# A hybrid S5 / RG-LRU block with a mixture of experts: the first block squares a coming token tile one unit early, tiles 2 and 3 have their own buffer, unused rows are zeroed there, and the expert loop ends one turn earlier

## The chip, the cores and the metric

The kernel runs on one core of a Trainium2 chip. The metric is the device time of one execution in microseconds (us). The engines are named PE (TensorE), DVE (VectorE), ACT (ScalarE), POOL (GpSimd) and SP (SyncE, which here only issues transfers). Each engine executes its own list of instructions in order and waits on semaphores.

## The reference

For 2048 tokens of width 1024 (float32), with one layer:

```
h = rms_norm(x) ;  proj = h @ w_in            # 1024 x 4608: [s5 in | lru x | lru gate | gate_a | gate_b]
y_a = glu(gelu(S5 scan of proj[s5])) ;  y_b = (gated linear recurrence of conv4(proj[lru x]) * gelu(proj[lru gate])) @ w_lru_out
x = x + (sigmoid(gate_a) * y_a + sigmoid(gate_b) * y_b) @ w_o
x = x + MoE(rms_norm(x))                      # top 1 of 4 groups, then top 2 of 8 experts; 32 experts, 1024 -> 512 -> 1024
out = rms_norm(x)
```

## The kernel before

The program is a row of blocks with a barrier between them: `front` (norm, input projection, RG-LRU, constants of the S5 scan), `scan_and_project`, `mix_branches`, `project_and_route`, `place_tokens`, `run_experts`, `combine_and_norm`. Every matrix product is done as three matmuls of rounded parts (`matmul3`: high x high, high x low, low x high), so each weight block is split by ACT (high, L117) and DVE (low, L124) before PE can use it. The change touches `front`, `place_tokens` and `run_experts`.

**`front`.** The tokens are cut into 4 quarters of 512 tokens, the channels into 8 blocks of 128. A unit k (0 to 31) is one channel block of one quarter. In each unit PE makes the column blocks X, G, GA, GB and, in the first four units of a quarter, U: 24 matmuls of 128x512 each. The weight blocks come through a ring of three slots (`WeightRing`): SP loads block j once DVE has split block j-3, ACT and DVE split it, PE uses it. In unit k the DVE splits the blocks that PE uses from GB of this unit (index j0+3) on to GA of the next.

The normed and transposed tokens h of a quarter must stand before its first unit. Quarter 0 (token tiles 0 to 3, 128 tokens each) is prepared ahead of the units. The tiles of the next quarter are prepared during the units, one tile t = `next_tile(k)` in two units. A tile's steps are: load into one of two buffers `xin[:, t % 2]` (SP, L257), sum of squares (ACT `square`, L468), reciprocal root (POOL `root_mean`, L580 and L584), scaling in place (DVE `norm`, L682), transposition in two halves (PE `turn`, L380), gain (DVE `take`, L690), and split into high and low (`take_high` L475, `take_low` L696). In an even unit k the ACT squares tile t after `take_x`, the POOL computes the root at the head of the unit, the DVE norms after `head(k)`, and the PE turns the first half between GA and GB. The second half is turned in unit k+1 after G.

What stands around this in each engine's order: DVE runs per unit `split_gates` (L705, L706), `constants` (the S5 constants, in some units), `tail(k-1)` (the scan of the unit before, L756 to L769), `split_low(j0+3)`, `head(k)` (the convolution, L735 to L749), and then the further splits. ACT runs `take_x`, `take_g`, two gates, and then `decays(k)` (L509 to L525), `take_u` and one more split. POOL runs `gate_input(k)` (L589) and, from unit 7 on, `table(k)`, a long row of small multiplications. PE runs the S5 constants (`constants`, L409 to L435) between X and G; some of them wait for a DVE copy (`take_w`, L868) at the head of the same unit.

Ahead of the units the POOL also issues the loads of the small parameters: four rows of `conv_w` (L649), four vectors (L652), then lambda (L655), `s5_log_dt` (L657, two transfers with single elements broadcast over 64 partitions), B and C (L661, L664). SP issues there tiles 0 and 1, three ring blocks, tiles 2 and 3 (each after the buffer is free), the gate weights, three further ring blocks and tile 4.

**`run_experts`.** `place_tokens` sorts the 4096 assignments into tiles of 128 slots, 47 tiles in this run of at most 64. PE's loop runs once for each tile t: `gate(t+1)`, `turn_a(t)`, `up(t+1)`, `turn_x(t+2)`, `down(t)`. So in the last turn it also makes gate and up of a tile that does not exist. The first tile of an expert also has ACT and DVE split that expert's down weights after `turn_a` (L1978, L2048). SP writes zeros into the slot rows of the tiles that are not used (L1870), between the weight loads of experts 3 and 4.

Of the kernel before, what the change touches and what calls it, by code (L numbers as in the profile page):

```python
# [15 lines left out]
P = 128  # L16
# [115 lines left out]
def front(nc, d, ident, ring, hold):  # L132


    with ExitStack() as cx:
# [13 lines left out]
        next_tile = lambda k: 4 * (quarter(k) + 1) + channel(k) // 2 if quarter(k) + 1 < QUARTERS else None  # L149

# [83 lines left out]
        INPUTS = 16 * 11  # L234
        STORES = 2 * CBS
        (DT, ZR, ZI, ER, CO, SI, RA, RB, MR, MI, WR, WI, X1, X2, X3, X4) = range(16)
# [12 lines left out]
        with nc.Block() as block:  # L249

            @block.sync
            def _(sp):

                def load_x(t):
                    if t >= 2:
                        sp.wait_ge(turned, 2 * (t - 1))
                    sp.dma_start(xin[:, t % 2, :], d["x"][0, t * P:(t + 1) * P, :]).then_inc(x_in[t % 2], 16)  # L257
# [76 lines left out]
                for k in range(UNITS):  # L334
# [12 lines left out]
                    constants(k)  # L347
                    if k == UNITS - 2:
# [14 lines left out]
                sp.wait_ge(y_sent, 32 * UNITS)  # L363

            @block.tensor
            def _(pe):

                def turn(i):
# [9 lines left out]
                    for k in range(HALF):  # L378
                        at_ = (half * HALF + k) * P
                        last = nc.tensor.transpose(out[:, k, :], xin[:, t % 2, at_:at_ + P], ident[:, :])  # L380
# [79 lines left out]
            def _(act):  # L460

                def square(t):
# [5 lines left out]
                    nc.scalar.activation(sq[:, :], xin[:, t % 2, :], ACT.Square, accum_out=ss[:, t % 2:t % 2 + 1]).then_inc(squared, 1)  # L468
# [66 lines left out]
                for t in range(4):  # L535
                    square(t)
                    if t >= 1:
                        take_high(2 * t - 2)
                        take_high(2 * t - 1)
                    if t >= 1:  # L540
                        split_high(t - 1)
                take_high(6)
                take_high(7)
                act.wait_ge(lam_steps, 1)
                nc.scalar.activation(pt[:, 1, :], pt[:, 0, :], ACT.Exp, scale=-1.0).then_inc(lam_exp, 1)
                for k in range(UNITS):
# [17 lines left out]
                    split_high(j0 + RING + 3)  # L564
                    decays(k)
# [5 lines left out]
            def _(pool):  # L571
# [36 lines left out]
                def table(k):  # L608
# [13 lines left out]
                    if n == 0:  # L622
                        if b:
                            pool.wait_ge(stored, 16 * (STORES + 3 * b))
                        step(nc.gpsimd.memset(tab[:, 0, :, 0:1], 1.0))
# [19 lines left out]
                root_mean(0)  # L645
                root_mean(1)
# [1613 lines left out]
```

## Time and profile before

| | us |
|---|---|
| median of 3 runs (lowest, highest) | 2821.27 (2818.90, 2831.93) |
| the profiled execution | 2818.38 |
| its span | 2816.4 |
| PE busy in the span | 2451.8 (87%) |
| DVE busy | 1626.4 (58%) |
| ACT busy | 1191.2 (42%) |
| mean granted clock of PE | 0.937 |

The span is what the trace covers; some 2 us of the execution lie around it. `front` takes about the first 955 us, the experts those from about 1763 to 2718, `combine_and_norm` the last 98. A line of the timeline gives start, duration, engine, source line and operation, and in brackets how long the engine sat idle just before and who released it. PEclk is the granted clock: 1.00 is 2.4 GHz and 0.50 is 1.2 GHz.

### The profile page before, as it was taken

The numbers are of one execution on the slowest core, as the hardware profiler recorded it, in microseconds if no ns is written. First come the engines' busy times: TensorE is split into PE (matmuls) and PEld (weight loads), VectorE is DVE, ScalarE is ACT, GpSimd is POOL, SyncE is SP. The second block draws the span as 40 slices with busy tenths as digits, with TensorE's granted clock in tenths as the row PEclk, the third lists the DMA queues.
The fourth block names the chain that finished last, engine by engine and source line by source line (L and its number), as shares of the span: only waits on it lengthen the run. The fifth ranks groups of instructions, "written<-read, shape, count | busy, mean of one in ns | idle before, by whom it ended". The sixth has DMA issues, their size and how long they took to land. (4 is left out here: it accounts for less than half of the span.)

```text
span 2816.4 us, 33947 instructions
## 1 busy us (share of the span) xinstructions
PE 2451.8 (87%) x11070; PEld 1989.5 (71%) x11071; DVE 1626.4 (58%) x1856; ACT 1191.2 (42%) x1268; POOL 376.8 (13%) x591
## 2 busy tenths in 40 slices
PE   5999999999999789879887995799999899998850
PEld 4877777877778667767666884678887678786640
DVE  5668657767755555546662214643546765656746
ACT  4566455555555422122211110543445655546622
POOL 3032305131500000000000000100000000100024
PEclk9999999999999899989998996899999999999975
DMA  7474464556465788969976664495667876778749
GB/s 126 145 174 121 127 172 133 162 143 165 130 167 155 218 236 266 273 194 271 293 230 216 198 200 186 174 347 217 225 222 275 330 289 238 280 280 329 288 185 367
DMA packets 493995, 615.82 MB, mean 219 GB/s; under 512 B 52048, under 2 KB 323408, under 8 KB 492368
## 3 DMA queue, kind: packets, MB, share of 16 engines
q1 hardware_dynamic: 451456, 456.51, 52.8%
q10 hardware_dynamic: 30048, 114.83, 10.3%
q0 software_dynamic: 12400, 43.32, 4.7%
q8 instruction: 51, 0.84, 0.1%
q14 instruction: 40, 0.33, 0.0%
HBM read 470.26 MB, written 144.32 MB: 218 GB/s over the span
## 5 line engine op out<-in xcount | busy, mean ns | idle before, releaser
L74 PE MATMUL a_ps<-h_hi,ring_hi 128*128 128x512 f32 x1152 | 460.4, 400 | 4.0 <-DVE h_lo L696 3.7
L76 PE MATMUL a_ps<-h_hi,ring_lo 128*128 128x512 f32 x1152 | 454.9, 395 | 0.0
L75 PE MATMUL a_ps<-h_lo,ring_hi 128*128 128x512 f32 x1152 | 454.6, 395 | 0.0
L124 DVE TENSOR_TENSOR ring_lo<-ring_raw,ring_hi 128x1024 fp32r<-128x1024 f32 x208 | 255.5, 1231 | 254.5 <-ACT ring_hi L117 254.5
L2048 DVE TENSOR_TENSOR w_in_lo<-w_in_raw,w_in_hi 128x2048 fp32r<-128x2048 f32 x128 | 287.5, 2289 | 57.0 <-ACT w_in_hi L1978 57.0
L117 ACT CAST ring_hi<-ring_raw 128x1024 fp32r<-128x1024 f32 x208 | 217.2, 1044 | 210.3 <-PE s_ps_b L76 159.2
L74 PEld LDWEIGHTS a_ps<-h_hi,ring_hi 128*128 128x128 f32 x1152 | 220.7, 192 | 53.7 <-DVE h_lo L696 4.1
L1978 ACT CAST w_in_hi<-w_in_raw 128x2048 fp32r<-128x2048 f32 x128 | 237.5, 1906 | 45.9 <-PEq L1600 27.6
L76 PEld LDWEIGHTS a_ps<-h_hi,ring_lo 128*128 128x128 f32 x1152 | 219.9, 191 | 47.8
L75 PEld LDWEIGHTS a_ps<-h_lo,ring_hi 128*128 128x128 f32 x1152 | 220.4, 191 | 45.6
L74 PE MATMUL e_ps_g<-w_in_hi,e_xt_hi 128*128 (+1 forms) x384 | 161.6, 421 | 54.2 <-DVE w_in_lo L2048 42.5
L1992 ACT CAST e_xt_hi<-e_ps_t 128x1024 fp32r<-128x1024 f32 x48 | 48.7, 1015 | 266.9 <-issue 168.7
L75 PE MATMUL e_ps_g<-w_in_lo,e_xt_hi 128*128 (+1 forms) x384 | 158.3, 412 | 0.0
L76 PE MATMUL e_ps_g<-w_in_hi,e_xt_lo 128*128 (+1 forms) x384 | 157.9, 411 | 0.0
L74 PE MATMUL e_ps_u<-w_in_hi,e_xt_hi 128*128 (+1 forms) x384 | 155.9, 406 | 0.0
L74 PE MATMUL e_ps_y<-w_down_hi,e_at_hi 128*128 128x512 f32 x376 | 152.6, 406 | 0.2
L2048 DVE TENSOR_TENSOR w_down_lo<-w_down_raw,w_down_hi 128x2048 fp32r<-128x2048 f32 x64 | 143.6, 2286 | 14.9 <-ACT w_down_hi L1978 14.9
L75 PE MATMUL e_ps_u<-w_in_lo,e_xt_hi 128*128 (+1 forms) x384 | 151.6, 395 | 0.0
L76 PE MATMUL e_ps_u<-w_in_hi,e_xt_lo 128*128 (+1 forms) x384 | 151.5, 395 | 0.0
L76 PE MATMUL e_ps_y<-w_down_hi,e_at_lo 128*128 128x512 f32 x376 | 148.7, 396 | 0.0
L75 PE MATMUL e_ps_y<-w_down_lo,e_at_hi 128*128 128x512 f32 x376 | 148.5, 395 | 0.0
L74 PEld LDWEIGHTS e_ps_g<-w_in_hi,e_xt_hi 128*128 128x128 f32 x384 | 76.2, 198 | 85.1 <-issue 65.3
(383 smaller groups left out, 4644.9 us busy)
## 6 DMA issues: line engine op xcount, KB each, us to landing
ring_raw<-in_w_in_dram SPq DMA_DIRECT2D x144, 512.0 KB, 4.1
w_in_raw<-in_expert_w_gate_dram SPq DMA_DIRECT2D x32, 2048.0 KB, 8.2
w_in_raw<-in_expert_w_up_dram SPq DMA_DIRECT2D x32, 2048.0 KB, 12.8
w_down_raw<-in_expert_w_down_dram ACTq DMA_DIRECT2D x31, 2048.0 KB, 13.2
y_slots<-e_y ACTq DMA_DIRECT2D x47, 512.0 KB, 5.5
ring_raw<-in_w_lru_out_dram SPq DMA_DIRECT2D x32, 512.0 KB, 5.8
ring_raw<-in_w_s_out_dram SPq DMA_DIRECT2D x32, 512.0 KB, 5.8
p_mix<-mix_t SPq DMA_DIRECT2D x32, 512.0 KB, 5.3
```

The source lines that it names most:

```text
L74: nc.tensor.matmul(out, l_hi, r_hi, start=start, stop=False)
L75: nc.tensor.matmul(out, l_hi, r_lo, start=False, stop=False)
L76: return nc.tensor.matmul(out, l_lo, r_hi, start=False, stop=stop)
L117: self.nc.scalar.copy(self.hi[:, slot, :, :], self.raw[:, slot, :, :]).then_inc(self.high, 1)
L124: self.nc.vector.tensor_tensor(self.lo[:, slot, :, :], self.raw[:, slot, :, :], self.hi[:, slot, :, :].bitcast(F32), ALU.subtract).then_in ...
L1978: nc.scalar.copy(hi[:, cols], raw[:, cols]).then_inc(done, 1)
L1992: nc.scalar.copy(xt_hi[:, :, :], ps_t[:, :, :]).then_inc(x_hi, 1)
L2048: tt_(lo[:, cols], raw[:, cols], hi[:, cols].bitcast(F32), ALU.subtract).then_inc(done, 1)
```

## The change

- Tiles 2 and 3 are loaded into `tab`, a table buffer that is free until unit 7. Their loads wait only for tiles 0 and 1 to have landed.
- For tiles 4 and later except tile 4 itself, `square` moves from the even unit k to the end of unit k-1, ahead of `decays(k-1)`; `root_mean` moves to unit k-1 ahead of `gate_input(k-1)`; `norm` moves to the head of unit k on DVE. Tile 4 keeps `square` and `root_mean` in unit 0, and its `norm` moves ahead of `head(0)`.
- The order ahead of the units changes: all four `root_mean` stand before the POOL's parameter loads; DVE takes the tiles first and splits ring blocks 1 and 2 at the end; ACT likewise.
- In units 4 to 20 SP writes zeros to two tiles of slot rows in each (tiles 32 to 64, 33 in all, in runs of 128 elements). The loop of zero writes in `run_experts` goes, with its buffer, its two small steps in `place_tokens` (L1733, L1734) and the POOL's memset (L1881).
- PE's loop over the expert tiles and the POOL's gathers end one turn earlier; the last tile has only `turn_a` and `down`.

```
+        coming_tile = lambda k: next_tile(k + 1) if k % 2 == 1 and k + 1 < UNITS else None
+        FIRST_FILLED = 2 * SEQ // P
+        x_at = lambda t: tab[:, t - 2, :, :].rearrange("p q m -> p (q m)") if t in (2, 3) else xin[:, t % 2, :]
...
                 def load_x(t):
-                    if t >= 2:
+                    if t in (2, 3):
+                        sp.wait_ge(x_in[t % 2], 16)
+                    elif t >= 4:
                         sp.wait_ge(turned, 2 * (t - 1))
...
+                def fill_slots(k):
+                    for t in range(FIRST_FILLED + 2 * (k - 4), FIRST_FILLED + 2 * (k - 3)) if k >= 4 else ():
+                        if t <= MAX_TILES:
+                            sp.dma_start(d["y_slots"][t * P:(t + 1) * P, :].rearrange("p (a d) -> p a d", d=P),
+                                         none[:, :].unsqueeze(1).to_broadcast([P, D_MODEL // P, P])).then_inc(filled, 16)
...
                     constants(k)
+                    fill_slots(k)
...
@@ scalar, ahead of the units
-                for t in range(4):
-                    square(t)
-                    if t >= 1:
-                        take_high(2 * t - 2)
-                        take_high(2 * t - 1)
-                    if t >= 1:
-                        split_high(t - 1)
-                take_high(6)
-                take_high(7)
+                square(0)
+                square(1)
+                take_high(0)
+                take_high(1)
+                split_high(0)
+                square(2)
+                take_high(2)
+                take_high(3)
+                square(3)
+                for i in range(4, 8):
+                    take_high(i)
+                split_high(1)
+                split_high(2)
...
@@ scalar, unit k
-                    if t is not None:
-                        if k % 2 == 0:
-                            square(t)
-                        else:
-                            take_high(2 * t)
+                    if k == 0:
+                        square(t)
+                    if t is not None and k % 2 == 1:
+                        take_high(2 * t)
...
                     split_high(j0 + RING + 3)
+                    if coming_tile(k) is not None:
+                        square(coming_tile(k))
                     decays(k)
...
@@ gpsimd
-                root_mean(0)
-                root_mean(1)
+                for t in range(4):
+                    root_mean(t)
...
-                    if next_tile(k) is not None and k % 2 == 0:
+                    if k == 0:
                         root_mean(next_tile(k))
+                    if coming_tile(k) is not None:
+                        root_mean(coming_tile(k))
                     gate_input(k)
...
@@ vector, ahead of the units
                 norm(0)
+                norm(1)
                 for t in range(4):
                     take(2 * t)
-                    if t >= 1:
-                        split_low(t - 1)
-                    if t + 1 < 4:
+                    take(2 * t + 1)
+                    if t in (1, 2):
                         norm(t + 1)
-                    take(2 * t + 1)
                     take_low(2 * t)
                     take_low(2 * t + 1)
+                    if t == 0:
+                        split_low(0)
+                split_low(1)
+                split_low(2)
                 parameters()
@@ vector, unit k
+                    if t is not None and k % 2 == 0 and k:
+                        norm(t)
                     split_gates(k)
                     constants(k)
                     if k >= 1:
                         tail(k - 1)
                     split_low(j0 + RING)
+                    if k == 0:
+                        norm(t)
                     head(k)
                     if t is not None and k % 2 == 1:
                         take_low(2 * t)
-                    if t is not None and k % 2 == 0:
-                        norm(t)
...
@@ run_experts, sync
-                with sp.Fori(used, MAX_TILES + 1) as t:
-                    sp.dma_start(d["y_slots"][bass.ds(t * P, P), :].rearrange("p (a d) -> p a d", d=ZEROS),
-                                 zero[:, :].unsqueeze(1).to_broadcast([P, D_MODEL // ZEROS, ZEROS])).then_inc(filled, 16)
@@ run_experts, gpsimd
-                with pool.Fori(0, tiles(pool)) as t:
+                with pool.Fori(0, tiles(pool) - 1) as t:
                     gather(t + 2)
@@ run_experts, tensor
-                with pe.Fori(0, tiles(pe)) as t:
+                last_tile = tiles(pe) - 1
+                with pe.Fori(0, last_tile) as t:
...
+                turn_a(last_tile)
+                pe.sem_inc(g_made, 1)
+                pe.sem_inc(u_made, 1)
+                down(last_tile, expert_of(last_tile))
```

## Rows read from the trace of the kernel before

**Rows 1.** Waits of PE, 60 to 760 us: engine, line, releaser: us, times, longest.
```profile
PE a_ps_n L380 <- DVE a_xin L682: 30.7, 8, 5.8
```

**Rows 2.** Timeline of PE in unit 6: the turn and the matmuls behind it.
```profile
231.41 1.12 PE L380 MATMUL a_ps_n<-ident,a_xin 128*128 128x128 f32 x4 [5.13 <-DVE a_xin L682]
...
232.76 0.63 PE L75 MATMUL a_ps<-h_lo,ring_hi 128*128 128x512 f32 x1
...
235.08 0.39 PE L75 MATMUL a_ps<-h_lo,ring_hi 128*128 128x512 f32 x1
```

**Rows 3.** Timeline of DVE in unit 6.
```profile
211.27 0.29 DVE L705 CAST a_g_hi<-a_graw 128x256 fp32r<-128x256 f32 x1
...
225.12 1.22 DVE L124 TENSOR_TENSOR ring_lo<-ring_raw,ring_hi 128x1024 fp32r<-128x1024 f32 x1
...
230.61 0.75 DVE L682 TENSOR_SCALAR a_xin<-a_xin,a_rs 128x1024 f32<-128x1024 f32 x1
```

**Rows 4.** Timeline of ACT and POOL around the square of unit 6.
```profile
209.99 0.69 ACT L509 ACTIVATE a_rg<-a_ps_r,a_par 128x512 f32<-128x512 f32 x1
...
217.17 1.06 ACT L468 ACTIVATE a_sq<-a_xin 128x1024 bf16<-128x1024 f32 x1
...
218.68 0.74 POOL L584 TENSOR_TENSOR a_rs<-a_ms,a_half 128x1 f32<-128x1 f32 x1
```

**Rows 5.** Timeline of ACT, DVE and PE at the head of unit 10.
```profile
334.72 1.05 ACT L117 CAST ring_hi<-ring_raw 128x1024 fp32r<-128x1024 f32 x1
...
339.58 1.89 PE L435 MATMUL a_ps_c<-a_crx,a_bb 128*16 128x256 f32 x8 [1.55 <-DVE a_vw L868]
```

**Rows 6.** Timeline ahead of the units and in unit 0: SP, ACT, POOL, PE.
```profile
9.50 2.90 SPq L257 DMA_DIRECT2D a_xin<-in_x_dram  x2
...
14.29 1.06 ACT L468 ACTIVATE a_sq<-a_xin 128x1024 bf16<-128x1024 f32 x1 [2.08 <-DMA a_xin<-in_x_dram]
...
24.22 1.65 POOL L657 DMA_DIRECT2D a_ldt<-in_s_log_dt_dram  x2
...
26.47 3.70 SPq L257 DMA_DIRECT2D a_xin<-in_x_dram  x1
...
28.07 0.79 PE L74 MATMUL a_ps<-h_hi,ring_hi 128*128 128x512 f32 x1 [3.72 <-DVE h_lo L696]
...
52.34 1.06 ACT L468 ACTIVATE a_sq<-a_xin 128x1024 bf16<-128x1024 f32 x1 [14.45 <-DMA a_xin<-in_x_dram]
...
55.22 1.11 PE L380 MATMUL a_ps_n<-ident,a_xin 128*128 128x128 f32 x4 [8.03 <-DVE a_xin L682]
```

**Rows 7.** Transfers, 28 to 32 us: totals, share of each queue, landing of the issues.
```profile
DMA packets 11, 0.00 MB, mean 1 GB/s; under 512 B 11, under 2 KB 11, under 8 KB 11
...
q0 software_dynamic: 11, 0.00, 131.9%
...
a_xin<-in_x_dram SPq DMA_DIRECT2D x1, 512.0 KB, 25.8
```

**Rows 8.** Issues of transfers, whole run: what, engine, count, KB each, us to landing.
```profile
ring_raw<-in_w_in_dram SPq DMA_DIRECT2D x144, 512.0 KB, 4.1
...
s_pack<-a_none SPq DMA_DIRECT2D x4, 512.0 KB, 8.7
```

**Rows 9.** Timeline of SP in the experts: the zero writes.
```profile
1826.67 37.57 SPq L1870 DMA_DIRECT2D y_slots<-e_zero  x18
```

**Rows 10.** Timeline of PE, ACT and DVE in the last turn of the experts' loop.
```profile
2695.31 0.49 PE L74 MATMUL e_ps_g<-w_in_hi,e_xt_hi 128*128 x1 [0.36 <-DVE e_xt_lo L2060]
...
2713.27 0.40 PE L76 MATMUL e_ps_y<-w_down_hi,e_at_lo 128*128 128x512 f32 x1
...
2690.06 0.42 ACTq L1778 DMA_DIRECT2D w_down_raw<-in_expert_w_down_dram  x1
...
2704.12 4.50 DVE L2048 TENSOR_TENSOR w_down_lo<-w_down_raw,w_down_hi 128x2048 fp32r<-128x2048 f32 x2 [1.11 <-ACT w_down_hi L1978]
```

**Rows 11.** Issues of transfers, 2688 to 2712 us.
```profile
w_down_raw<-in_expert_w_down_dram ACTq DMA_DIRECT2D x1, 2048.0 KB, 9.1
```

More of the change, by code:

```diff
@@ L379, in turn @@
                         at_ = (half * HALF + k) * P
-                        last = nc.tensor.transpose(out[:, k, :], xin[:, t % 2, at_:at_ + P], ident[:, :])
+                        last = nc.tensor.transpose(out[:, k, :], x_at(t)[:, at_:at_ + P], ident[:, :])
                     last.then_inc(turned, 1)
@@ L467, in square @@
                         act.wait_ge(rstd, t - 1)
-                    nc.scalar.activation(sq[:, :], xin[:, t % 2, :], ACT.Square, accum_out=ss[:, t % 2:t % 2 + 1]).then_inc(squared, 1)
+                    nc.scalar.activation(sq[:, :], x_at(t), ACT.Square, accum_out=ss[:, t % 2:t % 2 + 1]).then_inc(squared, 1)
                 def take_high(i):
@@ L649, in _ @@
                         pool.dma_start(par[:, k, :], columns(d["conv_w"][0, k], LRU_BLOCKS)).then_inc(par_in, 16)
-                    root_mean(2)
                     for k, name in enumerate(PARAMS):
                         pool.dma_start(par[:, CONV_WIDTH + k, :], columns(d[name][0], LRU_BLOCKS)).then_inc(par_in, 16)
-                    root_mean(3)
                     for j, name in enumerate(("s5_lam_re", "s5_lam_im")):
@@ L1732, in _ @@
                 step(nc.vector.tensor_copy(keep["tile_end"][:, 1:E + 1], end[0:1, :]))
-                step(ts_(spare[:, :], end[0:1, E - 1:E], -1.0, MAX_TILES + 1.0, ALU.mult, ALU.add))
-                step(nc.vector.tensor_copy(keep["tile_end"][:, E + 1:E + 2], spare[:, :]))
                 dve.wait_ge(experts_turned, 1)
@@ L1811, in run_experts @@
         y = sb("y", [P, D_MODEL])
-        zero = sb("zero", [P, ZEROS])
         ps_t = cx.enter_context(nc.psum_tensor("e8_ps_t", [P, KT, P], F32))
@@ L1818, in run_experts @@
         (in_hi_split, in_lo_split, down_hi_split, down_lo_split, idc_done, x_in, turned, x_hi, x_lo, g_made, u_made, silu_done, a_done, a_turned, a_hi, a_lo, y_made, y_out,
-         y_sent, filled) = (sem(n) for n in (
+         y_sent) = (sem(n) for n in (
             "in_hi_split", "in_lo_split", "down_hi_split", "down_lo_split", "idc_done", "x_in", "turned", "x_hi", "x_lo", "g_made", "u_made", "silu_done", "a_done", "a_turned",
-            "a_hi", "a_lo", "y_made", "y_out", "y_sent", "filled"))
+            "a_hi", "a_lo", "y_made", "y_out", "y_sent"))
         end_of = lambda eng, e: eng.value_load(keep["tile_end"][0:1, bass.ds(e + 1, 1)], min_val=1, max_val=MAX_TILES - 1)
@@ L1874, in _ @@
                         next_loads(2 * i + j, j)
-                spare = sp.value_load(keep["tile_end"][0:1, N_EXPERTS + 1:N_EXPERTS + 2], min_val=1, max_val=MAX_TILES)
-                sp.wait_ge(filled, 16 * spare)
-                sp.sem_inc(order, 1)
             @block.gpsimd
             def _(pool):
-                nc.gpsimd.memset(zero[:, :], 0.0).then_inc(idc_done, 1)
+                pool.sem_inc(idc_done, 1)
                 def gather(t):
```

12 lines of the change are left out of this document (6 added, 6 removed).

## The prediction

> **What bounds the kernel now.** I read the page's busy shares first: PE is busy 87% of the span, so only what PE waits for counts. The reader should look next at PE's waits in the stretch that the change rewrites. From 60 to 760 us PE waits 30.7 us in 8 places for one thing, DVE's `norm` of the coming tile [rows 1]. The timeline of PE shows one of them: in unit 6 it is idle 5.13 us ahead of the turn at 231.41, and then it pays again, since the next matmuls take 0.43 us from start to start instead of 0.23, at the lower of the two clock levels (1.2 against 2.4 GHz) [rows 2]. The timelines of DVE, ACT and POOL say why: the root is ready at 219.4 (218.68 + 0.74) [rows 4], but `norm` stands behind constants, tail, split and head in DVE's list and starts at 230.61 [rows 3]. The largest single wait, 8.03 us, is in unit 0 and has another cause: tile 4, issued at 26.47, lands 25.8 us later [rows 6, 7].
>
> **Part 1, square, root and norm ahead of their turn, units 2 to 22.** The work is the same; it only moves. The gain is the waits (30.7 us) plus the slow matmuls. Six of the eight waits (3.39 to 5.79 us) are followed by slow matmuls, the two short ones (0.23, 2.77) are not. In unit 6 some 7 matmuls at +0.2 and a slower turn cost about 1.5 us; in units 8, 12 and 22 it is 11 or 12 matmuls. I count 54 at 0.2, plus 2.5 for turns and first matmuls: 13 us. That makes 43.7.
>
> What is late next is the split of the ring block for GB, which DVE makes just ahead of `head`. In unit 6 it ends at 226.3 [rows 3], while PE is ready at 231.41 - 5.13 = 226.28 [rows 2]: no slack at all. Now DVE first waits for the root, which needs ACT's square (1.2 us, starting at 209.99, ahead of `decays`) and POOL's 0.9, so 212.1 against DVE's 211.27 [rows 3, 4]; then norm 0.7. The block is 1.5 us late, the turn covers 0.6, and 0.9 remains. Unit 14 has the same pattern (1.0), unit 12 some 0.3; elsewhere I find 1 us of slack or more. That is 2.2 us in all.
>
> A new cost stands at the head of units 10 and 20. PE waits 1.55 us there for a DVE copy that follows ACT's last split of the unit before [rows 5]. That split is behind `decays`, so it comes 1.25 us later, and norm adds 0.7 on DVE ahead of the copy. The wait becomes 3.5, twice: 3.9 us. A wait of 3.39 lowered the clock elsewhere and one of 2.77 did not, so I add 2 us each: 4. If the clock holds, these 4 come back. Net: 43.7 - 2.2 - 3.9 - 4 = 33.6, with bounds 25 (1.5 us lost in all eleven even units, as in unit 6, instead of 2.2 in all) and 41.
>
> POOL's queue is no danger in the new place: in unit 7 the root now stands ahead of the table, where it stood behind it in unit 8. ACT's other work after the square (decays, `take_u`) feeds DVE's tail in the next unit, which has slack except where named.
>
> **Part 2, the start.** Tiles 2 and 3 no longer wait for a free buffer. ACT waited 2.08 us for tile 2 until 14.29, its load having been issued at 9.50 [rows 6]; now it stands right behind the three ring blocks, some 3 us earlier. Square and root of tile 2 end near 14.4, and DVE needs some 8.3 us for what is left of tiles 1 to 3 without ring splits between. So the first projection starts at about 22.9 instead of 28.07 [rows 6]. The bounds are 2 (the load's wait alone) and 7. In unit 0 PE needs 47.19 - 28.07 = 19.1 us up to the turn of tile 4 (55.22 - 8.03), so it is there at 42.0.
>
> But that turn hangs on tile 4's landing. From 28 to 32 us the DMA engines moved eleven packets, q0 holding 131.9% of them [rows 7]: the POOL's transfers of `s5_log_dt`, issued at 24.22 [rows 6], single elements broadcast to 64 partitions, stop everything for some 18 us. The POOL now issues them behind `root_mean(3)` and eight other loads: root near 17.0, plus 8.1, plus 2.8 gives 27.9, so the jam runs 3.7 us later, from about 30.5. SP issues tile 4 behind ring block 5, that is after `split_low(2)` near 25.3, at 25.8; by the order of the queue it would land at 31. Engine by engine that is a tie. I take it that most of tile 4 passes and a few engines are caught until theirs are free, 46.5 to 48. Then square, root and norm (2.9 us, 52.34 to 55.22) give a turn at 50.9 instead of 55.22: 4.3 gained. If it all passes, PE is held only by other loads of the jam: 12 gained. If it is caught whole, it lands at 56: 3.7 lost.
>
> By the Trainium skill ("DMA: Bandwidth & Descriptors", Queues, rings and completion order) each DMA engine takes turns between its queues packet by packet. By that rule the rest of tile 4 would pass between the two broadcast transfers, near 41, and the start would give 12 instead of 4.3. This trace speaks against it: 25.8 us to landing with both transfers ahead [rows 7].
>
> **Part 3, the zero writes.** 33 writes of 512 KB move behind the work of units 4 to 20, two a unit, on SP's own queue ahead of two or three ring loads. The nearest rows: 18 such writes took SP 37.57 us in the experts, 2.1 each with the engines full [rows 9]; the same source written in `front` landed after 8.7 us among others [rows 8]. So a pair puts between 4 and 17 us ahead of the next ring load. Such a load lands in 4.1 us [rows 8] and its block is split some 10 us after that, the least 6. I take 4 to 5 (writes queued back to back, as in rows 9): hidden, 0 us. In the experts the 18 writes held no wait of PE that I can find: 0.5 gained.
>
> **Part 4, the experts' last turn.** 48 matmuls, 12 us of PE, go. They are not 12 us of time: the last tile is the first of expert 31, and its down weights have to be split. They were issued at 2690.06 and needed 9.1 us [rows 10, 11]; without the extra gather beside them some 1.3 less, so they are there at 2697.9 to 2699.2. ACT needs 1.95 for the first half, DVE 2.25: `down` starts at about 2702.8 instead of 2707.8, but after 7 us of idleness, so its first 12 matmuls run at the lower level (+2.4). It ends near 2711.2 instead of 2713.7: 2.5 gained (1.5 to 12). The memset ahead of the first gather gives 0.3. `combine_and_norm` stays as it is, it only starts earlier.
>
> **The sum.** 33.6 + 4.3 + 0.5 + 2.5 + 0.3 = 41.2. From the profiled execution's own 2818.4 that is 2777.2. The median shown is 2.9 above that execution, the fastest run 0.5; I add 1 and forecast 2778.
>
> **The rivals.**
> - *Tile 4 passes the jam* (or the clock holds at units 10 and 20): 4 to 12 more, 2766 to 2774. For it speaks the earlier square of tiles 2 and 3; against it that the issue waits for the last ring split.
> - *DVE is the next bound.* In-order DVE waits for the square in each even unit and PE then waits for the GB block: part 1 gives 20 instead of 33.6, tile 4 is caught whole (8 worse): 2800. For it: no slack in units 6 and 14 [rows 2, 3]. Against it: DVE is busy 58%.
> - *The dummy tile gives its whole 12 us* (down weights early enough): 2768. Against it: DVE's split at 2704.12 follows ACT directly [rows 10].
> - *Slower: the zero writes starve the ring.* Place: SP's queue in units 4 to 20. If a pair costs 17 us as by the 8.7 of rows 8, a ring load is 7 us late in each of 17 units: 119 us, less the 41: about 2896. It decides from an average loss of 2.4 us a unit, that is from about 12 us a pair on. Against it: the page shows the DMA engines busy for about half of `front` (4 to 7 tenths in its slices).
>
> **How the numbers follow.** Forecast, tile 4 caught in part: 0.45. Tile 4 passing or clock held, or the dummy tile whole: 0.30. DVE bound or tile 4 caught whole: 0.20. Zero writes: 0.05, half of it slower than before. The range is 2764 to 2798. About 0.5% (14 us) is what a measurement can tell from no change: faster by more 0.94, within 0.03, slower 0.03.
>
> **What would show it.** PE's waits for `norm` gone in units 2 to 22, with waits of about 1 us at GB in units 6 and 14, and of 3 to 4 at the copy in units 10 and 20. First projection near 23 and the turn of tile 4 near 51 (42 or 59 decide between the cases). No wait of ACT for ring blocks in units 4 to 20. `down` of the last tile starting 5 us earlier and ending 2 to 3 earlier. I am wrong if PE waits for ring splits through units 4 to 20, or if the distance between PE's first projection and unit 24 shrinks by less than 25 us.

## The result, and the profile after

The changed kernel takes 2784.2 us (median of 4 runs, 2779.6 to 2786.5) against 2821.8 for the kernel before beside it: a ratio of 0.986, interval 0.983 to 0.989. It is faster, by 37.6 us or 1.4%. The forecast was 2778, with 2764 to 2798 as its range. The profiled execution took 2782.7 us with a span of 2780.9, against 2818.4 and 2816.4: 35.5 us less span, where the sum said 41.2.

The waits of PE from 60 to 760 us in the changed kernel (engine, line, releaser: us, times, longest), to be held against [rows 1]:

```profile
PE a_ps_c L449 <- DVE a_vw L889: 7.6, 3, 3.7
PE a_ps L74 <- DVE ring_lo L124: 3.4, 4, 1.5
```

The 30.7 us for `norm` are gone from the units; 11.0 us of other waits stand there, and 3.4 of their kind stood in the kernel before:

```profile
PE a_ps_c L435 <- DVE a_vw L868: 3.1, 2, 1.6
PE a_ps L74 <- DVE ring_lo L124: 0.3, 1, 0.3
```

So PE's waits fall from 34.1 to 11.0, by 23.1 us, where the sum had 24.6 (30.7 - 2.2 - 3.9). The timeline of PE has the four long ones, in units 6, 10, 14 and 20.

```profile
225.86 0.50 PE L74 MATMUL a_ps<-h_hi,ring_hi 128*128 128x512 f32 x1 [1.29 <-DVE ring_lo L124]
...
325.35 3.20 PE L449 MATMUL a_ps_c<-a_crx,a_bb 128*16 128x256 f32 x8 [3.58 <-DVE a_vw L889]
...
451.11 0.50 PE L74 MATMUL a_ps<-h_hi,ring_hi 128*128 128x512 f32 x1 [1.52 <-DVE ring_lo L124]
...
613.69 2.55 PE L449 MATMUL a_ps_c<-a_crx,a_bb 128*16 128x256 f32 x8 [3.74 <-DVE a_vw L889]
```

The reader should hold each against the term of the sum that it answers: the two waits for a split are near the 0.9 and 1.0 forecast, the two for the copy `a_vw` are the 3.5 forecast, and the group of eight behind them takes 3.20 and 2.55 us where [rows 5] has 1.89.

Ahead of unit 0 it looks different. Timeline of SP, ACT, POOL and PE in the changed kernel, the answer to [rows 6]:

```profile
6.53 2.56 SPq L263 DMA_DIRECT2D a_tab<-in_x_dram  x2
...
14.24 1.06 ACT L482 ACTIVATE a_sq<-a_tab 128x1024 bf16<-128x1024 f32 x1 [2.06 <-DMA a_tab<-in_x_dram]
...
28.46 1.66 POOL L676 DMA_DIRECT2D a_ldt<-in_s_log_dt_dram  x2
...
27.67 1.00 SPq L263 DMA_DIRECT2D a_xin<-in_x_dram  x1
...
24.67 0.80 PE L74 MATMUL a_ps<-h_hi,ring_hi 128*128 128x512 f32 x1 [2.16 <-DVE h_lo L717]
...
53.77 1.06 ACT L482 ACTIVATE a_sq<-a_xin 128x1024 bf16<-128x1024 f32 x1 [20.41 <-DMA a_xin<-in_x_dram]
...
56.66 1.12 PE L394 MATMUL a_ps_n<-ident,a_xin 128*128 128x128 f32 x4 [14.00 <-DVE a_xin L703]
```

Tile 2's load is issued 3.0 us earlier (6.53 against 9.50) and its square starts at 14.24 instead of 14.29: nothing of it arrived. The first projection starts 3.40 us earlier, and the turn of tile 4 starts 1.44 us later, after 14.00 us of waiting instead of 8.03. Tile 4's load needed 26.1 us, though it was issued 0.8 us ahead of the first load of `s5_log_dt`.

The start of ACT's copy of the X product (`take_x`) marks each unit, so the difference between the two timelines says where the time came from:

| unit | before | after | lead |
|---|---|---|---|
| 0 | 36.4 | 31.8 | 4.5 |
| 1 | 76.3 | 77.6 | -1.3 |
| 9 | 308.1 | 291.8 | 16.3 |
| 11 | 370.9 | 358.0 | 12.9 |
| 19 | 609.7 | 579.9 | 29.8 |
| 21 | 667.3 | 641.5 | 25.8 |
| 25 | 776.6 | 744.4 | 32.2 |

From unit 1 to unit 25 the lead grows by 33.5. At the other end, the last turn of the experts in the changed kernel (PE, ACT, DVE), for [rows 10]:

```profile
2669.52 0.79 PE L74 MATMUL e_ps_y<-w_down_hi,e_at_hi 128*128 128x512 f32 x1 [6.65 <-DVE w_down_lo L2066]
...
2665.23 3.71 ACT L1996 CAST w_down_hi<-w_down_raw 128x2048 fp32r<-128x2048 f32 x2
...
2667.17 4.49 DVE L2066 TENSOR_TENSOR w_down_lo<-w_down_raw,w_down_hi 128x2048 fp32r<-128x2048 f32 x2 [1.11 <-ACT w_down_hi L1996]
```

From DVE's split of the last but one down weights to that of the last it is 18.7 us before (2685.40 to 2704.12) and 14.3 after (2652.89 to 2667.17). PE now waits 6.65 us for the split, and the first matmuls behind it are slow, which costs back a little of the 4.4: some 4.2 are left at the end of `down`. The books: -1.3 at the start, 33.5 in the units, 4.2 in the last turn, and -1.2 in the last stage, whose length (from the load of the final gain to the end of the span) was 98.4 us before and 99.6 after with the same code. Together 35.2 of the 35.5; the other 0.3 came between unit 25 and the last turn of the experts.

### The profile page after: what moved, and what is told of

Same layout as the page of the kernel before. It is cut to its first block and busy times, and to the rows that moved or that the text cites. A ratio compares the mean times of both kernels' runs of the same rounds, so it can differ in the third digit from the quotient of the medians.

```text
span 2780.9 us, 33709 instructions
## 1 busy us (share of the span) xinstructions
PE 2429.3 (87%) x11014; PEld 1972.0 (71%) x11015; DVE 1629.5 (59%) x1854; ACT 1191.1 (43%) x1268; POOL 374.6 (13%) x588
## 3 DMA queue, kind: packets, MB, share of 16 engines
q10 hardware_dynamic: 30048, 114.83, 10.4%
## 5 line engine op out<-in xcount | busy, mean ns | idle before, releaser
L1901 POOL COPY e_idc<-ids 128x1 uint32 (+1 forms) x48 | 21.2, 442 | 831.0 <-PE e_ps_t L1921 796.7
```

The lines of the kernel that those rows point to most:

```text
L1901: nc.gpsimd.tensor_copy(idc[:, :], ids[:, bass.ds(t, 1)]).then_inc(idc_done, 1)
```

## The experiments

All ratios are to the kernel before, timed beside each. Lines of the profile move by one or two with an edit. "Landing" is the time from a load's issue to its end. A kernel that left the 33 zero writes out altogether (E3) has no result, since the unused rows of `y_slots` then hold no numbers; so nothing prices these writes by themselves.

**E1. Tile 4 ahead of the ring blocks.**

```diff
                     load_g(1)
+                    sp.wait_ge(x_in[0], 32)
+                    sp.wait_ge(turned, 2)
+                    sp.dma_start(x_at(4), d["x"][0, 4 * P:5 * P, :]).then_inc(x_in[0], 16)
                     for j in range(RING):
                         load_w(RING + j)
-                    load_x(4)
```

> The changed kernel with the load of token tile 4 issued about 13 us earlier, ahead of ring blocks 3 to 5 instead of behind them. Theory (tile 4 is late only because its load is issued at 27.7 us, just as the loads of s5_log_dt of 28.5 us fill the queues, and lands 26 us later): its load lands before 25 us, the square starts right behind the split of block 3 (about 33.4 instead of 53.8), the 14.0 us wait of TensorE at the first turn of unit 0 goes, and 14 to 16 us with it: 2768 to 2771 us. Rival (the same queues also hold what TensorE needs next, so the wait only moves to a weight block or to the first constants): 4 us or less gained, with a new wait of about 10 us in units 0 to 3.

Measured: 2777.2 us, ratio 0.983 (0.981 to 0.985), some 7 us faster than the changed kernel. The 14.0 us wait is gone and unit 1 is 10.4 us earlier, but unit 2 only 6.9. Timeline of ACT and PE:

```profile
52.59 1.05 ACT L117 CAST ring_hi<-ring_raw 128x1024 fp32r<-128x1024 f32 x1 [8.37 <-DMA ring_raw<-in_w_in_dram]
...
78.94 0.80 PE L74 MATMUL a_ps<-h_hi,ring_hi 128*128 128x512 f32 x1 [4.58 <-DVE ring_lo L124]
```

ACT now waits 8.37 us for a ring block, and its gates and root of unit 0 end late, so DVE's constants and tail run late in unit 1 and PE waits 4.58 us for a split. Of the 14.0 us wait, 6.9 are left as a gain from unit 2 on, half of the 14 to 16 of the theory. Both readings had a part: the wait went, and the same queues held what was needed next.

**E2. The loads of `s5_log_dt` behind tile 4.** GpSimd waits for tile 4's landing and issues them last; SP's order is that of the change.

```diff
-                    for r in range(2):
-                        pool.dma_start(ldt[64 * r:64 * r + 64, :],
-                                     d["s5_log_dt"][0].rearrange("(q r) -> r q", r=2)[r:r + 1, :].to_broadcast([64, PAIRS])
-                                     ).then_inc(loaded, 16)
...
+                    pool.wait_ge(x_in[0], 48)
+                    for r in range(2):
+                        pool.dma_start(ldt[64 * r:64 * r + 64, :],
+                                     d["s5_log_dt"][0].rearrange("(q r) -> r q", r=2)[r:r + 1, :].to_broadcast([64, PAIRS])
+                                     ).then_inc(loaded, 16)
```

> The changed kernel with the two loads of s5_log_dt issued last of GpSimd's, after tile 4 has landed; SyncE's order is as in the changed kernel. Theory (the log_dt loads, each a row sent to 64 partitions element by element, are the jam): tile 4, issued at about 27.7, lands within 10 us instead of 26.1, and the first turn of unit 0 waits under 2 us instead of 14.0; 12 to 15 us gained, 2769 to 2773. Rival (the b and c loads behind them make the jam, or all together): the landing stays at 20 us or more and nothing is gained. Both: if the exponential of log_dt now waits at the end of unit 0, ScalarE shows it and a part is given back.

Measured: 2778.1 us, 0.984 (0.982 to 0.986). Tile 4 lands after 14.5 us, PE waits 4.29: a large part of the jam, but not all of it, as the theory had it (under 10 us, and under 2). The loads of `s5_b` and `s5_c`, about 22 us each in the changed kernel, land after 8 to 9, and those of `s5_log_dt` still need 18.1 with only ring blocks beside them. Issues of transfers, 20 to 62 us:

```profile
a_ldt<-in_s_log_dt_dram POOLq DMA_DIRECT2D x2, 4.0 KB, 18.1
...
a_lam<-in_s_lam_re_dram POOLq DMA_DIRECT2D x1, 8.0 KB, 7.9
a_lam<-in_s_lam_im_dram POOLq DMA_DIRECT2D x1, 8.0 KB, 8.2
```

**E12. `s5_b` and `s5_c` behind tile 4, `s5_log_dt` in its place.** The counterpart of E2: the six loads stand behind the same wait (the load of `s5_d` moves ahead of it).

> The changed kernel with the loads of s5_b and s5_c moved behind tile 4's landing, s5_log_dt in its place. Theory (the two jams add: of 20 us over the usual landing of 6, log_dt makes 11.6 and b with c 8.5, from e2): tile 4 lands 17 to 18 us after its issue, the wait at the first turn is 5 to 7 us. Rival (log_dt alone holds tile 4 all the time, and b and c are only served in its shadow): the landing stays at 23 us or more, the wait at 11 or more. In both the constants of unit 0 and 1 (the exponential of log_dt waits for all of these loads) may come later and give a part back.

Measured: 2792.0 us, 0.988 (0.986 to 0.990). Issues of transfers from 20 to 62 us (what, engine, count, KB each, us to landing), and the POOL's timeline:

```profile
a_xin<-in_x_dram SPq DMA_DIRECT2D x1, 512.0 KB, 25.6
a_ldt<-in_s_log_dt_dram POOLq DMA_DIRECT2D x2, 4.0 KB, 19.1
a_braw<-in_s_b_re_dram POOLq DMA_DIRECT2D x1, 128.0 KB, 4.5
...
54.07 1.18 POOL L682 DMA_DIRECT2D a_braw<-in_s_b_re_dram  x1 [23.03 <-DMA a_xin<-in_x_dram]
...
61.48 0.20 POOL L599 TENSOR_TENSOR a_ms<-a_ss,a_half 128x1 f32<-128x1 f32 x1
```

The rival is right and my adding up was wrong: the landing stays at 25.6 us, so log_dt alone is enough to hold tile 4, and the b and c loads are served in its shadow. PE's wait grew to 18.81 us for a reason that I had not put down: the POOL makes tile 4's root only after these six issues, from 61.48.

**E11. `s5_log_dt` as whole rows.** One load sends the 32 numbers to each of 128 partitions; the exponential picks every second one.

```diff
-        ldt = sb("ldt", [P, PAIRS])
+        ldt = sb("ldt", [P, 2 * PAIRS])
...
-                    for r in range(2):
-                        pool.dma_start(ldt[64 * r:64 * r + 64, :],
-                                     d["s5_log_dt"][0].rearrange("(q r) -> r q", r=2)[r:r + 1, :].to_broadcast([64, PAIRS])
-                                     ).then_inc(loaded, 16)
+                    pool.dma_start(ldt[:, :], d["s5_log_dt"][0:1, :].to_broadcast([P, 2 * PAIRS])).then_inc(loaded, 16)
...
-                        nc.scalar.activation(sc[:, DT, :], ldt[:, :], ACT.Exp).then_inc(exps, 1)
+                        halves = ldt[:, :].rearrange("p (q r) -> p r q", r=2)
+                        nc.scalar.activation(sc[0:64, DT, :], halves[0:64, 0, :], ACT.Exp)
+                        nc.scalar.activation(sc[64:P, DT, :], halves[64:P, 1, :], ACT.Exp).then_inc(exps, 1)
```

> The changed kernel with s5_log_dt loaded as a row to each of 128 partitions and nothing else; tile 4 is still issued at about 27.7. Theory (the element-by-element form of this load is its share of the jam): tile 4 lands about 14.5 us after its issue, as in e2 where that load was moved behind it, the wait at the first turn of unit 0 falls from 14.0 to about 4, and 6 to 7 us are gained. Rival (not the element form but 128 partitions reading one spot of memory at once makes it slow): the landing stays at 22 us or more, and the load itself takes over 12 us.

Measured: 2764.7 us, 0.979 (0.977 to 0.981), 19.5 below the changed kernel and far more than I expected. Issues of transfers, 20 to 62 us, first of the changed kernel:

```profile
a_xin<-in_x_dram SPq DMA_DIRECT2D x1, 512.0 KB, 26.1
a_ldt<-in_s_log_dt_dram POOLq DMA_DIRECT2D x2, 4.0 KB, 18.2
```

and of E11, from 28 to 48 us:

```profile
a_xin<-in_x_dram SPq DMA_DIRECT2D x1, 512.0 KB, 11.1
...
a_ldt<-in_s_log_dt_dram POOLq DMA_DIRECT2D x1, 16.0 KB, 7.1
```

The one load brings twice the bytes of both old ones together, and it lands in 7.1 us instead of 18.2. All 128 partitions still read one spot of memory, so that spot alone is not the cause. Neither are the single numbers alone: the two loads of `s5_lam` also go in numbers of 4 bytes, 2048 in each as in both old loads together, but each from its own place, and E2 shows them landing after 7.9 and 8.2 us beside 18.1 for `s5_log_dt`. What is slow here is the two together, 2048 reads of 4 bytes from a spot of 128 bytes; E11 makes them 128 reads of a row. No run separates the number of reads from their size. The Trainium skill has this as a rule: a load whose last dimension is not contiguous goes in one descriptor for each element, and should be rearranged ("DMA: Bandwidth & Descriptors", Rules for kernel authors); by these medians it is worth 19.5 us here, though the loads of `s5_lam`, which go element by element too, cost far less. Tile 4 lands 15.0 us sooner, the timeline shows no wait of PE in units 0 to 5, and unit 1 starts 16.1 us earlier (77.6 to 61.4). That is more than the 14.0 us wait: the slow matmuls behind it go too. Of the 19.5 only these 16.1 have their cause in the trace; the two profiled executions are 14.6 apart. The granted clock shows the slow matmuls gone. The stretch from 40 to 80 us (start to end, us, busy of PE, PEld, DVE, ACT, POOL, clock, DMA share, GB/s), first of the changed kernel, then of E11:

```profile
40.00:80.00 40.00, 26.00 (x106) 21.07 (x105) 15.40 (x38) 17.96 (x24) 2.04 (x3) 0.79 0.56 107
```
```profile
40.00:80.00 40.00, 40.00 (x181) 32.98 (x180) 28.65 (x58) 24.35 (x32) 2.52 (x3) 1.00 0.48 140
```

**E9. E1 and E11 together.**

> The changed kernel with tile 4's load early (as the kernel e1) and s5_log_dt loaded as one load that sends the whole row of 32 numbers to each of 128 partitions, in place of two that send every second number to 64 partitions one by one; its exponential is taken in two halves. Theory (what gave back half of e1's gain was the same jam, which held ring blocks 5 and 6, so ScalarE's splits and with them the gates of unit 0 and VectorE's tail in unit 1): block 5 lands in time, no wait of TensorE for a split in unit 1 is over 1.5 us, unit 2 starts 13 to 15 us earlier than in the changed kernel; 2768 to 2772 us. Rival (the b and c loads alone hold blocks 5 and 6 as long): as e1, 7 us, 2777.

Measured: 2765.0 us, 0.979 (0.977 to 0.981), the same as E11. Unit 1 starts at 60.4, unit 2 17.1 us earlier than in the changed kernel. What E1 gave back was the jam's, as the theory says (13 to 15 us at unit 2 were expected); with the jam gone, the early load is worth nothing, since tile 4 is in time either way.

**E13. The kernel before with whole rows.**

> The kernel before with s5_log_dt loaded as a row to each of 128 partitions and nothing else: what the old start is worth once the jam is gone, to be held against e11, the changed kernel with the same load. Theory (the change's start gains the 3.7 us between the two first projections, 28.07 and 24.35, and only the jam took it back): the first projection still starts at 28.1, the 8.0 us wait at the first turn of unit 0 goes, take_x of unit 1 comes 10 to 11.5 us earlier, at 65 to 66.3, which is 3.7 to 5 us behind e11's 61.4; 2809 to 2813 us. Rival (the old start had a slack in unit 0 that the new one has not, so that both reach unit 1 together even without the jam): unit 1 at 61 to 62.5, 2806 to 2808 us.

Measured: 2806.2 us, 0.995 (0.994 to 0.997). The first projection starts at 28.83, unit 1 at 66.3, 4.9 us behind E11: without the jam the new start is worth what its first projection gains, and a little more. The total is 3 us below my bound, because the lead grew on from 10.0 in unit 1 to 15.0 in unit 25, in units that this load doesn't touch. Most of that is the clock. In unit 22 both kernels wait alike for `norm`, but only in the kernel before do slow matmuls follow, ten of them; 2.7 of the 5.0 come there. Timeline of PE, first the kernel before, then E13:

```profile
706.96 1.12 PE L380 MATMUL a_ps_n<-ident,a_xin 128*128 128x128 f32 x4 [3.39 <-DVE a_xin L682]
```
```profile
694.67 0.66 PE L380 MATMUL a_ps_n<-ident,a_xin 128*128 128x128 f32 x4 [3.37 <-DVE a_xin L681]
```

In E4, whose units are those of before, the lead moved too, between -4.1 and -1.1: executions scatter by a few us.

**E6. The new start alone**, on the kernel before.

> The kernel before with the new start alone: tiles 2 and 3 loaded apart, the new order of squares, takes and splits before unit 0, and the norm of tile 4 ahead of the convolution; units from 2 on as before, zero rows and dummy expert tile as before. Theory (the first projection starts 3.4 us earlier and the later issue of tile 4 gives all of it back and 1.3 more): 2821 to 2824 us, with a wait of 12 to 15 us at the first turn of unit 0 (8.0 before) and the first projection at 24.7. Rival (in the changed kernel it was the units' new order that pushed unit 0; the start alone keeps its 3.4 us): 2817 to 2819, with a wait near 8 us.

Measured: 2821.1 us, 1.000 (0.999 to 1.001). First projection at 24.65, wait at the first turn 13.69, unit 1 starts 1.7 us later than before. The theory, in place and size.

**E5. The square, root and norm ahead of their turn alone**, on the kernel before.

> The kernel before with one edit of the change: from unit 1 on, the coming tile is squared and scaled a unit ahead of its turn. Theory (all of the gain in the units is this): unit 25 starts 33 to 34.5 us earlier than in the kernel before, 2787 to 2789 us. Rival (a part of it needs the new start, as tiles 2 and 3 apart from xin let tile 4 be squared differently): 25 to 30 us, 2791 to 2797.

Measured: 2787.1 us, 0.989 (0.987 to 0.990). The lead over the kernel before is 32.0 us at unit 25, 1 less than the least of the theory, and 32.5 from unit 1 on. So part 1 is the change's gain, without any help from the start: E5 is within 3 us of the whole change.

**E4. No expert tile past the last, alone.**

```diff
-                with pool.Fori(0, tiles(pool)) as t:
+                with pool.Fori(0, tiles(pool) - 1) as t:
...
-                with pe.Fori(0, tiles(pe)) as t:
+                last_tile = tiles(pe) - 1
+                with pe.Fori(0, last_tile) as t:
...
+                turn_a(last_tile)
+                pe.sem_inc(g_made, 1)
+                pe.sem_inc(u_made, 1)
+                down(last_tile, expert_of(last_tile))
```

> The kernel before with one edit of the change: no expert tile past the last (GpSimd gathers one tile less, TensorE runs gate, up and turn of that tile no more; the zero rows are still written among the experts). Theory (the dummy tile's gate and up products stood between the last two down products, 4 us longer than what VectorE's split of the last down weights leaves as the new bound): 3.5 to 4.5 us gained, 2817 to 2818.5, with a wait of about 6.6 us for w_down_lo ahead of the last down product. Rival (the dummy's products ran in time that the last down weights' landing takes anyway, and what the trace of after shows comes from the writes that left the experts): 0 to 1 us gained, 2821 to 2822.

Measured: 2819.1 us, 0.999 (0.998 to 1.000): 1.7 us instead of the 3.5 to 4.5 expected, and the interval holds anything from none to 5. The times don't decide between the two readings; the trace speaks for the theory. Timeline of PE and DVE:

```profile
2703.58 0.80 PE L74 MATMUL e_ps_y<-w_down_hi,e_at_hi 128*128 128x512 f32 x1 [6.65 <-DVE w_down_lo L2053]
...
2686.95 4.50 DVE L2053 TENSOR_TENSOR w_down_lo<-w_down_raw,w_down_hi 128x2048 fp32r<-128x2048 f32 x2 [0.97 <-ACT w_down_hi L1983]
2701.23 4.49 DVE L2053 TENSOR_TENSOR w_down_lo<-w_down_raw,w_down_hi 128x2048 fp32r<-128x2048 f32 x2 [1.10 <-ACT w_down_hi L1983]
```

14.3 us between the splits again, with the 6.65 us wait, and here the zero rows are still written among the experts: the 4 us are the dummy tile's. In this execution unit 25 came 1.2 us later than before and the last stage took 102.4 us instead of 98.4, which hides them.

**E8. Tiles 2 and 3 ahead of ring blocks 0 to 2**, on the changed kernel.

> The changed kernel with the loads of tiles 2 and 3 issued ahead of weight blocks 0 to 2. Theory (what sets tile 2's landing at 14.2 us is the bytes queued before it, 2.5 MB, not when it is issued): its square starts at about 8.5 to 10, the first split of block 0 gets later, and the first projection starts between 21 and 23 instead of 24.67; but the 14 us wait at tile 4's turn takes all of it, since tile 4 is still issued beside the log_dt loads: 2779 to 2785. Rival (the load's issue order does not matter, all land together): the square of tile 2 stays at 14 and the first projection at 24.7, or later as block 0 arrives last.

Measured: 2785.7 us, 0.987 (0.985 to 0.988). Timeline of SP, then ACT:

```profile
4.61 1.66 SPq L263 DMA_DIRECT2D a_tab<-in_x_dram  x2
...
13.31 1.04 ACT L117 CAST ring_hi<-ring_raw 128x1024 fp32r<-128x1024 f32 x1 [2.23 <-DMA ring_raw<-in_w_in_dram]
14.26 1.05 ACT L482 ACTIVATE a_sq<-a_tab 128x1024 bf16<-128x1024 f32 x1
```

Tiles 2 and 3 now land in 4.6 us (7.4 in the changed kernel), but ACT splits ring block 0 ahead of the square of tile 2, and that block comes at 13.31 instead of 11.14. The square starts at 14.26, without a wait of its own, and the first projection at 25.14. The theory holds for the landing and fails for the projection: I moved bytes in the queue and did not look at what ACT's list does with them. The projection needs the tiles and block 0, in whichever order they come.

**E7. The norm of an even unit just ahead of the convolution**, on the changed kernel.

```diff
-                    if t is not None and k % 2 == 0 and k:
-                        norm(t)
                     split_gates(k)
...
-                    if k == 0:
+                    if t is not None and k % 2 == 0:
                         norm(t)
                     head(k)
```

> The changed kernel with VectorE's norm of an even unit moved from the head of the unit to just ahead of the convolution (behind the constants, the tail and one split). Theory (the norm at the unit's head is what pushes VectorE's copy a_vw in units 10 and 20): TensorE's wait for that copy falls from 3.6 and 3.7 us back to about 1.6 each, the few slow matmuls behind it go, and 4 to 6 us are gained: 2778 to 2780. Rival (VectorE is simply full in these units, so that the norm costs the same elsewhere): the wait at the gate of block B in units 6 and 14 grows by as much as the other falls, or the turn of the tile waits for the norm; no gain, within 1 us.

Measured: 2778.0 us, 0.984 (0.982 to 0.986). The timeline of PE, units 10 and 20:

```profile
323.83 3.46 PE L449 MATMUL a_ps_c<-a_crx,a_bb 128*16 128x256 f32 x8 [2.58 <-DVE a_vw L889]
...
611.31 1.89 PE L449 MATMUL a_ps_c<-a_crx,a_bb 128*16 128x256 f32 x8 [2.67 <-DVE a_vw L889]
```

1.0 us less in both, not the 2.0 of the theory; the rest is not the norm's. The time is in the theory's range all the same, 6.2 us below the changed kernel, but the trace doesn't say that the edit earned it: 3.9 of lead stand at unit 25, and E8, without this edit, has 3.4 there. In units 6 and 14 PE now waits 0.79 and 1.08 us for the norm instead of 1.29 and 1.52 for a split.

**E10. E9 and E7, and the square behind the unit's last split.**

```diff
-                    if coming_tile(k) is not None:
-                        square(coming_tile(k))
                     decays(k)
                     if (k, U) in index:
                         take_u(k)
                         split_high(j0 + RING + 4)
+                    if coming_tile(k) is not None:
+                        square(coming_tile(k))
```

(and the POOL's `root_mean` between `gate_input` and `table`.)

> The kernel e9 with, in the units, the norm just ahead of the convolution (as e7) and the square of the coming tile behind the last split of the unit (GpSimd's root between its product and its table). Theory (of the 3.6 and 3.7 us wait for a_vw in units 10 and 20, 1.0 each came from the norm, shown by e7, and 1.0 each from the square, which stands ahead of ScalarE's last split): that wait is 1.6 again as in the kernel before, and the waits for a split in units 6 and 14 stay under 1: 4 to 6 us faster than e9, 2763 to 2768. Rival (the remaining 1.0 is not the square's): the wait stays at 2.6, 1 to 2 us faster than e9.

Measured: 2754.0 us, 0.975 (0.974 to 0.977): the fastest of all, 30 us below the changed kernel and 11 below E9, where 4 to 6 were expected. Waits of PE, 60 to 760 us:

```profile
PE a_ps_n L396 <- DVE a_xin L704: 1.6, 2, 0.9
PE a_ps_c L451 <- DVE a_vw L890: 1.2, 3, 0.5
PE a_ps L74 <- DVE ring_lo L124: 0.7, 2, 0.4
```

3.5 us in all, where the changed kernel has 11.0. The wait for `a_vw` is 0.5 us, less than the 1.55 of the kernel before. The timeline of DVE and POOL at the head of unit 10 shows how, first E7, then E10:

```profile
320.07 1.45 DVE L124 TENSOR_TENSOR ring_lo<-ring_raw,ring_hi 128x1024 fp32r<-128x1024 f32 x1 [6.99 <-ACT ring_hi L117]
321.45 0.70 DVE L726 CAST a_g_hi<-a_graw 128x256 fp32r<-128x256 f32 x1
322.18 0.90 DVE L727 TENSOR_TENSOR a_g_lo<-a_graw,a_g_hi 128x256 fp32r<-128x256 f32 x1
...
320.52 1.48 POOL L612 TENSOR_TENSOR a_tab<-a_tab,a_powers 128x256 f32<-128x256 f32 x1
```
```profile
303.27 1.22 DVE L124 TENSOR_TENSOR ring_lo<-ring_raw,ring_hi 128x1024 fp32r<-128x1024 f32 x1 [5.95 <-ACT ring_hi L117]
304.42 0.28 DVE L727 CAST a_g_hi<-a_graw 128x256 fp32r<-128x256 f32 x1
304.74 0.42 DVE L728 TENSOR_TENSOR a_g_lo<-a_graw,a_g_hi 128x256 fp32r<-128x256 f32 x1
...
304.37 0.19 POOL L603 TENSOR_TENSOR a_ms<-a_ss,a_half 128x1 f32<-128x1 f32 x1 [5.68 <-ACT a_sq L484]
```

DVE waits 5.95 us for ACT's split instead of 6.99: that is the square, 1.0 us. The other 1.1 I had not expected. The three instructions of DVE ahead of the copy take 1.45, 0.70 and 0.90 us in E7, while the POOL builds its table, and 1.22, 0.28 and 0.42 in E10, where the POOL stands still until 304.37 because its root waits for the later square. The copy of weights to `a_g_hi` took 0.29 us in the kernel before too, in unit 6, ahead of the POOL's first table [rows 3]. Between units 10 and 21 the lead over E9 grows by 12.3 us; the two waits are 6.2 of it, the rest is slow groups behind them, which E9 has and E10 has not, and shorter waits in units 12 and 14.

## Why the prediction was right, and where it was not

- *Part 1: 33.6 forecast, 33.5 by the lead from unit 1 to 25; 32.5 alone (E5).* That the two meet to 0.1 is luck: by the same measure E8, E11, E9 and E2, whose units have the same code, give 36.6, 35.0, 32.4 and 32.6. But its terms hold too. Waits left at GB: 1.29, 1.52 and 0.33 for 0.9, 1.0 and 0.3. The copy's wait: 3.58 and 3.74 for 3.5. With what follows them, units 10 and 20 lost 3.4 and 3.9 us of lead (units 9 to 11 and 20 to 21), 7.3 for the 7.9 in the sum.
- *Within it, the cause of the copy's wait.* I put 1.25 on the square and 0.7 on the norm. E7 takes away 1.0 with the norm, E10 a further 2.1: 1.0 for the square, 1.1 for DVE running undisturbed by the POOL. The first two are right in kind; the third stood in the kernel before as well, and I did not see it.
- *Part 2, the start: 4.3 gained forecast, 1.3 lost. This is the step that failed,* and its 5.6 us are about the difference between the sum of 41.2 and the span's 35.5. Three of its numbers missed. "Now it stands right behind the three ring blocks, some 3 us earlier": the issue was, the landing not (14.24 for 14.29), so the first projection came at 24.67 for my 22.9; in E8, with the tiles ahead of the ring blocks, their landing fell from 7.4 to 4.6 us, so it was the load ahead of them that filled the 3 us. From that, tile 4's issue came at 27.67 for 25.8, since SP waits for `split_low(2)`. And "most of tile 4 passes and a few engines are caught": it was caught whole. That case was among the rivals (0.20, with DVE as the bound), with 3.7 lost; it landed at 53.8 for 56. The case that the forecast rests on, at 0.45, did not come; the time is in the range because part 2 is small beside part 1.
- *The cause given for the jam was right,* and E2, E12 and E11 make it shown rather than argued: log_dt's two loads alone are enough (E12), and in another form they do not do it (E11). E13 and E6 give the price: the start is worth 4.9 us without the jam, nothing with it.
- *Part 3, the zero writes: 0.5 gained forecast.* The load of a ring block lands after 4.5 us instead of the 4.1 of [rows 8]. "No wait of ACT for ring blocks in units 4 to 20" did not hold to the letter. Timeline of ACT in unit 4:

```profile
171.81 1.05 ACT L117 CAST ring_hi<-ring_raw 128x1024 fp32r<-128x1024 f32 x1 [5.78 <-DMA ring_raw<-in_w_in_dram]
```

  That wait is not the writes', since the first of them is issued at 180.73 and the kernel before has it too (6.12 us, at 171.29), and PE does not wait behind it; there is no other. A pair took SP 1.3 to 3.8 us and a write landed after 6.0; my bounds reached to 8.7. The rival of a starved ring did not come. The 0.5 in the experts is below what these runs resolve; a kernel with only this edit wasn't tried, so that this part stays by the trace alone.
- *Part 4, the last turn: 2.5 forecast, 4.2.* Right in kind (DVE's split of the last down weights bounds it, not the 12 us of PE), mis-sized in two terms: `down` starts 16.6 us after the last split but one instead of 22.4, so 5.8 us are saved where I had 5.0, and 1.6 are given back by slow matmuls where I had 2.4, since 8 ran slow and not 12.

Against the sum: start -5.6, units -0.1, last turn +1.7, zero writes and memset -0.5 (0.8 forecast, 0.3 seen between unit 25 and the last turn, not resolved), last stage -1.2. That is -5.7, as much as the sum was too high.

## What to carry to other kernels

A load that was issued earlier is not a load that lands earlier: ask how many bytes stand ahead of it, and which instruction of the engine's own list stands before the one that uses it. When one transfer lands late beside others, look at everything that was issued within its flight, in what pieces it goes and where it reads; a few kilobytes in 4-byte pieces from one spot cost more here than megabytes in rows, and a different form of that small load was worth more than moving the large ones around it. When work is moved ahead of its turn, put it behind the last thing in its new place that somebody waits for (E10), not ahead of it.

## What was not expected of the hardware

- Two loads of 4 KB each, in numbers of 4 bytes to 64 partitions out of one spot of 128 bytes, need 18.2 us and stop nearly everything else. In the changed kernel, transfers from 34.5 to 36 us, while the loads of tile 4, `s5_b` and `s5_c` are pending:

```profile
DMA packets 0, 0.00 MB, mean 0 GB/s; under 512 B 0, under 2 KB 0, under 8 KB 0
```

  Being ahead in the order of issue does not help: tile 4 was 0.8 us ahead and was caught whole. What happens then, from 36 to 38 us in the same trace (queue: packets, MB, share; packets that began earlier count whole, so a share can pass 100%):

```profile
q0 software_dynamic: 26, 0.00, 219.6%
q1 hardware_dynamic: 18, 0.06, 8.7%
```

  From 36 to 42 us q1, the queue of tile 4, moved 27 packets, 0.10 MB, so of some 4 KB each: not two for each of 16 engines, where tile 4 has 32 KB, eight of them, an engine. The Trainium skill's rule that each DMA engine takes turns between its queues packet by packet ("DMA: Bandwidth & Descriptors", Queues, rings and completion order) agrees with this. It was I who read it wrongly ahead: by it one packet passes between two long ones, not "the rest of tile 4", and the 12 us that I worked out from it did not follow.
- DVE is slowed by the POOL: the same CAST takes 0.28 us beside an idle POOL (E10) and 0.70 beside a busy one (E7), the subtraction behind it 0.42 and 0.90. The POOL is slowed too: its multiplication at 320.52 takes 1.48 us, those before it 0.61 to 0.74. The Trainium skill tells of one pair of ports that DVE and GpSimd share, held by one instruction at a time ("SBUF — State Buffer", SBUF: two separate sides); these rows agree with it.
- The same wait does not always cost the same. Behind the 3.58 us wait in unit 10 the group of eight took 3.20 us in the changed kernel and 1.89 in E8:

```profile
325.06 1.89 PE L449 MATMUL a_ps_c<-a_crx,a_bb 128*16 128x256 f32 x8 [3.58 <-DVE a_vw L889]
```

  In the eight kernels that wait 3.57 to 3.76 us in these two places (the changed one, E1, E2, E5, E8, E9, E11, E12), the group took 2.38 to 3.57 us thirteen times and 1.89 three times. In E7 one such group took 3.46 behind a wait of only 2.58, and in E13 none was slow behind 3.37. So there is no length of wait in these traces from which on the clock falls, as I had taken it between 2.77 and 3.39; behind 3.6 us the loss came mostly, but not always.
- The last stage took 98.4 to 102.4 us in four executions with the same code in it (before, change, E4, E5), which is more than two of the four parts of this change were worth.
